# Two-layer diffusion trunk on one core: z projections inside the DeltaNet steps, transposed modulation rows, prompt state in a buffer of its own

## The chip, the cores and the metric

The kernel runs on one core of one Trainium2 chip, as one program. The metric is device time in microseconds (us). The kernel before takes 1793.92 us, the median of 3 runs (1790.57 to 1795.79).

## The reference, cut to what matters

All data are fp32. There are T = 384 tokens, 128 of a prompt and 256 of a sample, and a width of 1024. Layer 0 mixes the tokens with an RG-LRU (8 blocks of 128) beside a gated DeltaNet (8 heads of 128). Layer 1 is a gated linear attention, and both layers end in a mixture of 16 experts. The change lies in layer 0 and in its adaLN modulation:

```python
y_br, x_br, qkv, z, a_raw, b_raw = _split(h @ w_in, [...])
...
lru_out = (jax.nn.gelu(y_br.astype(F32)) * (h_f + h_b)).astype(h.dtype)
...
v_new = u_c - einsum(w_c, s)                            # one chunk of the delta rule
o = einsum(q_c * exp(gc_c), s) + einsum(qk_c, v_new)
s = s * exp(g_last) + einsum(k_dec, v_new)
...
gdn_out = _gated_rms_norm(o_f + _rev(o_b), z, gdn_norm_g)   # norm(o) * g * silu(z)
out = jnp.concatenate([lru_out, gdn_out], axis=-1) @ w_out
```

The z columns of the projection are not needed before the last line but one. The y columns are needed for the gelu that multiplies the LRU's output. Each layer's six modulation vectors are a product of silu(c) with an adaLN matrix. The prompt's final DeltaNet state is an output, and the sample starts from a cached state.

## The kernel before, in words

Instructions are written out by hand for each engine: `sp` issues nearly all loads, `pe` is TensorE, `act` ScalarE, `dve` VectorE and `pool` GpSimd. Each engine works its own list in order, and semaphores join them. Layer 0 is a loop over two head groups g (`HG`), four heads each.

**Projection blocks.** The weights of a group stream as 1 MB units through a ring of six slots (`group_unit`, L517 to L527). A unit holds two blocks of 128 output columns. `pe` runs 24 blocks b (from L714 on), 8 products of 128x128 by 128x384 each at L721, into bank 0 or 1 in turn. The order of the kinds is `KINDS = "kxqvzy"`: blocks 16 to 19 are z, 20 to 23 are y. Between the blocks stand the LRU's gates (`gates`, L661), transposes to token order (`to_tokens`, L684) and other small products.

`act` takes each block out of its bank (L1348 to L1365): copies for the convolution, Silu for z (L1361), Gelu for y (L1365). The y blocks alternate between two buffers `gy`, so from the third y block on the Gelu waits for `y_mixed`: `if b >= 22: act.wait_ge(y_mixed, g * 4 + (b - 21))`. Behind that, in the same pass of the loop, `act` has the LRU's square root (L1376, in `LRU_SCANS`) and gate functions (`lru_gates`, L1328 to L1338, in `LRU_GATES`).

`dve` runs the convolutions (L1841 to L1848), the LRU's factors (L1855 to L1858, in `LRU_FACTORS`) and scans (L1862 to L1875), a triangular solve of 31 columns spread over the passes (`SOLVE_AT`, two instructions each at L1937 and L1939), its transposes back (`small_back`, L1943 and L1944), and the product of the LRU with y (L1979), which signals `y_mixed`.

**DeltaNet steps.** When `act` has passed all blocks (`half_act`), `pe` makes six Gram tiles (L740), which `act` copies out (L1406, after `half_dve`). Three steps `stp` follow (L777 to L879). Each handles a forward and a backward chunk x, in banks 0 to 2 and 3 to 5. Their products come in this order: row broadcasts (L787), from step 1 on keys times state (L794), three levels of a block inverse (L807 and L819, L833 and L837, L845, then a turn at L852), a broadcast for the queries (L826), the new values (L862), the outputs (L871, L872) and the state update (L876). Between them `act` and `dve` copy, exponentiate and multiply tiles.

The remaining modulation units run between those products, into banks 6 and 7: four units ahead of L807 (`modulate_first`), then one ahead of L826, L845 and L852 each (`modulate_more`; two in step 2), 16 narrow products a unit at L601. A unit's row has to be turned into columns: `act` or `dve` copies the bank to `mrow1` (L1427, L2034), and `turn_rows` (L607) multiplies each stretch of 128 by a constant `fold` of two columns, 8 products after L807 and 6 (4 in step 2) ahead of L862. `modulation` (L1746) adds the bias. The opening does the same with 8 units and one `turn_rows` per two units, all four behind the last unit.

**State.** After step 0 `dve` copies the prompt's state into `S` (L2053). `sp` stores it, waits for the store (`state_saved`), loads the cached state into the same `S` (L535 to L537), and goes on with unit 23. `pe` waits for that load in step 1 at L794.

A group ends with the gated norm (L883, L1456, L1459, L2060 to L2065) and the next one begins.

## Time and profile before

| | us |
|---|---|
| median of 3 runs | 1793.92 |
| profiled execution, its own time | 1794.58 |
| its span, first to last instruction | 1792.7 |
| TensorE busy in the span | 1569.7 (88%) |
| VectorE, ScalarE, GpSimd busy | 525.9, 471.9, 146.3 |
| mean granted TensorE clock (1 is full speed) | 0.885 |

The profile records one execution. Times count from the start of its span. A matrix product in fp32 shows as two records, so a block of 8 products is x16 in a row. "Idle before" tells how long an engine had nothing to do before an instruction and what released it. The granted clock is 0.50 or 1.00 at any moment, and a stretch's value is the mean. Group 0 of layer 0 runs from about 60 to 386 us and group 1 repeats it 324 us later.

### The profile page before, as it was taken

The numbers are of one execution on the slowest core, as the hardware profiler recorded it, in microseconds if no ns is written. First come the engines' busy times: TensorE is split into PE (matmuls) and PEld (weight loads), VectorE is DVE, ScalarE is ACT, GpSimd is POOL, SyncE is SP. The second block draws the span as 40 slices with busy tenths as digits, with TensorE's granted clock in tenths as the row PEclk, the third lists the DMA queues.
The fourth block names the chain that finished last, engine by engine and source line by source line (L and its number), as shares of the span: only waits on it lengthen the run. The fifth ranks groups of instructions, "written<-read, shape, count | busy, mean of one in ns | idle before, by whom it ended". The sixth has DMA issues, their size and how long they took to land.

```text
span 1792.7 us, 19855 instructions
## 1 busy us (share of the span) xinstructions
PE 1569.7 (88%) x7352; PEld 931.4 (52%) x7352; DVE 525.9 (29%) x1292; ACT 471.9 (26%) x893; POOL 146.3 (8%) x188
## 2 busy tenths in 40 slices
PE   5798988979998897996999998499999879999974
PEld 3464566745556685545433333457776554333324
DVE  1657732335675232013000000263332330000002
ACT  1325532222454222022111111254331311111111
POOL 0000011200000111001000000103232010000001
PEclk8899966679998666997999999789999979999997
DMA  9121235232224463136699997600303557999962
GB/s 366 61 92 59 95 141 189 90 129 77 83 71 145 155 235 136 48 131 262 249 406 402 412 387 302 234 5 12 153 12 128 202 190 277 402 413 397 402 250 106
DMA packets 65334, 354.20 MB, mean 198 GB/s; under 512 B 7952, under 2 KB 8208, under 8 KB 28240
## 3 DMA queue, kind: packets, MB, share of 16 engines
q1 hardware_dynamic: 47888, 316.13, 45.0%
q10 hardware_dynamic: 13888, 24.13, 4.0%
q0 software_dynamic: 3456, 12.58, 1.9%
q8 instruction: 65, 1.06, 0.2%
q14 instruction: 37, 0.30, 0.1%
HBM read 331.30 MB, written 27.27 MB: 200 GB/s over the span
## 4 chain that ended last, share of the span: by engine, by line
PE 69%; DMA 10%; DVE 9%; ACT 5%; issue 4%; SPq 1%; ACTq 0%; POOL 0%; DVEq 0%; POOLq 0%
PE bank L721 9%; PE bank L962 8%; PE bank L980 5%; PE bank L1013 5%; PE bank L896 5%; DMA work<-ws 5%; DMA ring<-ws 4%; PE bank L1174 3%; PE bank L601 3%; PE bank L1025 3%; PE bank L1250 2%; PE bank L1185 2%; PE bank L607 2%; PE bank L950 2%; PE bank L826 1%
## 5 line engine op out<-in xcount | busy, mean ns | idle before, releaser
L721 PE MATMUL bank<-hT,ring 128*128 128x384 f32 x768 | 269.6, 509 | 16.6 <-issue 10.6
L721 PEld LDWEIGHTS bank<-hT,ring 128*128 128x128 f32 x768 | 150.5, 200 | 126.7 <-issue 26.8
L2195 DVE TENSOR_TENSOR work<-bank,work 128x512 f32<-128x512 f32 x12 | 8.3, 693 | 307.7 <-PE bank L962 307.7
L962 PE MATMUL bank<-work 128*128 128x512 f32 x192 | 91.5, 630 | 6.4 <-DMA work<-ws 6.1
L962 PE MATMUL bank<-ring,work 128*128 128x512 f32 x192 | 89.3, 618 | 8.5 <-DMA ring<-ws 8.5
L896 PE MATMUL bank<-mix,ring 128*128 128x384 f32 x256 | 85.0, 496 | 8.7 <-DVE mix L2065 8.7
L1174 PE MATMUL bank<-hT,ring 128*128 128x384 f32 x256 | 86.9, 500 | 2.0 <-ACT work L1579 1.4
L601 PE MATMUL bank<-ring,small 128*32 128x256 f32 x768 | 71.7, 529 | 18.1 <-DMA ring<-ws 18.1
L980 PE MATMUL bank<-work 128*64 128x512 f32 x320 | 75.5, 597 | 5.7 <-DMA work<-ws 5.7
L2197 DVE TENSOR_TENSOR work<-bank,work 64x512 f32<-64x512 f32 x20 | 13.7, 684 | 223.0 <-ACT work L1507 145.7
L896 PEld LDWEIGHTS bank<-mix,ring 128*128 128x128 f32 x256 | 49.6, 194 | 44.0 <-DVE mix L2065 9.3
L980 PE MATMUL bank<-ring,work 128*64 128x512 f32 x320 | 72.3, 596 | 0.0
L1174 PEld LDWEIGHTS bank<-hT,ring 128*128 128x128 f32 x256 | 49.8, 196 | 37.7 <-issue 2.8
L962 PEld LDWEIGHTS bank<-work 128*128 128x128 f32 x192 | 38.0, 201 | 58.4 <-issue 50.6
L962 PEld LDWEIGHTS bank<-ring,work 128*128 128x128 f32 x192 | 36.5, 196 | 59.7 <-issue 47.9
L1507 ACT ACTIVATE work<-bank 64x512 f32<-64x512 f32 x20 | 11.9, 597 | 206.0 <-PE bank L980 206.0
L1687 POOL DMA_INDIRECT mix<-y_slots,flag x12 | 12.0, 999 | 585.4 <-DMA y_slots<-work 582.4
L980 PEld LDWEIGHTS bank<-work 128*64 128x64 f32 x320 | 23.5, 137 | 56.4 <-issue 45.1
L601 PEld LDWEIGHTS bank<-ring,small 128*32 128x32 f32 x768 | 27.9, 141 | 47.6 <-issue 30.8
L980 PEld LDWEIGHTS bank<-ring,work 128*64 128x64 f32 x320 | 22.9, 137 | 48.2 <-issue 47.2
L1843 DVE SCALAR_TENSOR_TENSOR work<-work,small 128x387 f32<-128x387 f32 x64 | 45.5, 711 | 2.3
L1025 PE MATMUL bank<-work 128*64 128x512 f32 x160 | 39.9, 644 | 6.3 <-ACT work L1546 6.3
(382 smaller groups left out, 2438.4 us busy)
## 6 DMA issues: line engine op xcount, KB each, us to landing
ring<-ws SPq DMA_DIRECT2D x192, 1024.0 KB, 8.9
work<-ws SPq DMA_DIRECT2D x96, 1024.0 KB, 14.0
y_slots<-work ACTq DMA_DIRECT2D x24, 256.0 KB, 5.9
x_slots<-s_gla SPq DMA_DIRECT2D x22, 256.0 KB, 6.9
work<-x_slots ACTq DMA_DIRECT2D x40, 128.0 KB, 6.8
y_slots<-work ACTq DMA_DIRECT2D x40, 128.0 KB, 7.7
work<-x_slots ACTq DMA_DIRECT2D x16, 256.0 KB, 8.0
work<-lruw_in ACTq DMA_DIRECT2D x8, 256.0 KB, 2.7
```

Source lines behind the costliest of these rows:

```text
L601: last = mm(out[j:j + 32], cs[:, k, :], w[:, :, k, :], start=(k < 4), stop=(k >= 4))
L607: last = mm(out[:, 2 * m:2 * m + 2], rows[:, m * P:(m + 1) * P], cc("fold"), start=True, stop=True)
L721: last = mm(bank[b % 2][:, 0:T], w[:, b % 2, k, :], hT[:, k, :], start=(k == 0), stop=(k == KD - 1))
L896: last = mm(bank[m % 2][:, 0:T], w[:, k, :], mix[:, k, :], start=(k == 0), stop=(k == 2 * KD - 1))
L950: last = mm(bk[half][:, m * CAP:(m + 1) * CAP], htok[:, t, f * P:(f + 1) * P], sel[e][:, t, :], start=(t == 0), stop=(t == NT - 1))
L962: last = mm(bank[2 + kind][:], xg[p % 2][:, k, :], w[:, k % 4, :], start=(k == 0), stop=(k == KD - 1))
L980: last = mm(out, x[:, k % 4, k // 4, :], w[:, k % 4, :], start=(k == 0), stop=(k == KD - 1))
L1013: last = mm(bank[5 + half][:], hidT1[:, j * P:(j + 1) * P], w[:, j % 2, half * 512:(half + 1) * 512], start=(j == 0), stop=(j == 3))
L1025: last = mm(bank[5][half * NARROW:(half + 1) * NARROW], hidT1[:, j * NARROW:(j + 1) * NARROW], w[:, j % 2, half * 512:(half + 1) * 512], s ...
L1174: last = mm(bank[2 * i + m][:, 0:T], w[:, m, k, :], hT[:, k, :], start=(k == 0), stop=(k == KD - 1))
L1185: last = mm(bank[4 + t // 2][:, t % 2 * 256:t % 2 * 256 + 256], hT[:, k, t * P:(t + 1) * P], w[:, k, :], start=(k == 0), stop=(k == KD - 1))
L1843: link(STT(acc, x[:, n:n + 387], w[:, n:n + 1], acc, ALU.mult, ALU.add), g * CONV)
```

## The change

The order of the kinds becomes `"kxqvyz"`. Only 20 blocks (`AHEAD`) are projected ahead of the steps, the y blocks last; LRU gates 2 and 3 and the columns of the solve move up to fit 22 passes instead of 28 (`act`) and 26 (`dve`). The Gelu waits for `y_mixed` from block 18 on. The four z blocks run in the steps, into bank 7: block 0 in step 0 and block 2 in step 1 ahead of the outputs (`LATE_BLOCK`), block 1 in step 1 and block 3 in step 2 ahead of L833 (`EARLY_BLOCK`). `act` copies them out (`keep_late`), which after the second block of a unit frees its slot; one Silu over all four follows after the steps.

The Gram tiles no longer wait for `half_act` but for the last Gelu and the last gate tanh; their copies no longer wait for `dve` to be done. For that `xc` moves behind the area that Gs and Qs cover.

Modulation units run in pairs through bank 6 alone. `dve` transposes a pair's bank in blocks of 32x32 instead of a copy, and `turn_rows` needs four products with a constant of 32 columns. In the opening three of the four turns stand between the units. The prompt's state goes to `quad[x]["qe"]`, which step 0 leaves unused now, so that `S` is loaded as soon as the solve is done. The exponentials for the queries move ahead of other copies on `act`.

```diff
-KINDS = "kxqvzy"
+KINDS = "kxqvyz"
+AHEAD = 20
-LRU_GATES = (8, 12, 16, 19)
+LRU_GATES = (8, 12, 15, 18)
-SOLVE_AT = dict(zip(range(12, 22), ((0, 1), (1, 3), (3, 5), (5, 7), (7, 11), (11, 15), (15, 19), (19, 23), (23, 27),
-                                    (27, 31))))
+SOLVE_AT = dict(zip(range(12, 21), ((0, 1), (1, 3), (3, 5), (5, 9), (9, 13), (13, 17), (17, 21), (21, 26), (26, 31))))
...
+EARLY_BLOCK, LATE_BLOCK = {1: 1, 2: 3}, {0: 0, 1: 2}
...
+                sp.wait_ge(solved_done, g + 1)
+                sp.dma_start(S, s_gdn[g]).then_inc(state_loaded, 16)
...
                     sp.wait_ge(s_done, g * 4 + (d + 1))
-                    sp.dma_start(st_gdn[g, d], S[:, d]).then_inc(state_saved, 16)
-                sp.wait_ge(state_saved, g * 32 + 32)
-                sp.dma_start(S, s_gdn[g]).then_inc(state_loaded, 16)
+                    sp.dma_start(st_gdn[g, d], quad[d]["qe"]).then_inc(state_saved, 16)
...
             def turn_rows(out, rows, n):
 
-                for m in range(n):
-                    last = mm(out[:, 2 * m:2 * m + 2], rows[:, m * P:(m + 1) * P], cc("fold"), start=True, stop=True)
+                parts = rows[:, 0:n * P].rearrange("p (m q r) -> p m q r", q=4, r=32)
+                for q in range(4):
+                    last = mm(out[32 * q:32 * q + 32, 0:2 * n], cc("fold32"), parts[:, :, q, 0:2], start=True, stop=True)
...
-                pe.wait_ge(half_act, g + 1)
+                pe.wait_ge(proj_read, g * 24 + (AHEAD + 2))
+                pe.wait_ge(lru_tanh, g * 4 + 4)
...
+                def modulate_pair(stp, r):
+
+                    if r % 2:
+                        pe.wait_ge(mod_rows, g * 11 + (4 + 4 * stp + r))
+                    if r == 2:
+                        pe.wait_ge(mod_read, g * 6 + (2 + 2 * stp + 1))
+                    for j in range(2 * r, min(2 * r + 2, sum(STEP_UNITS[stp]))):
+                        modulate_unit(MOD_AT[(stp, j)], bank[6][:, j % 2 * 256:j % 2 * 256 + 256], range(KD))
...
+                    for k in range(KD):
+                        last = mm(bank[7][:, 0:T], w[:, i % 2, k, :], hT[:, k, :], start=(k == 0), stop=(k == KD - 1))
+                    last.then_inc(proj_done, 1)
...
-                    modulate_first(stp)
+                    modulate_pair(stp, 0)
...
-                    turn_first(stp)
+                    modulate_pair(stp, 1)
...
-                    modulate_more(stp, 0)
...
+                    turn_units(stp, 0)
+                    if stp in EARLY_BLOCK:
+                        late_block(EARLY_BLOCK[stp])
...
-                    modulate_more(stp, 1)
+                    modulate_pair(stp, 2)
...
-                    modulate_more(stp, 2)
+                    if stp < 2:
+                        modulate_pair(stp, 3)
...
-                    turn_second(stp)
...
+                    turn_units(stp, 1)
+                    if stp in LATE_BLOCK:
+                        late_block(LATE_BLOCK[stp])
...
-                            if b >= 22:
-                                act.wait_ge(y_mixed, g * 4 + (b - 21))
+                            if b >= 18:
+                                act.wait_ge(y_mixed, g * 4 + (b - 17))
...
+                def keep_late(i):
+
+                    act.wait_ge(proj_done, g * 24 + (AHEAD + i + 1))
+                    A(mix[:, g * 4 + (KD + i), :], bank[7][:, 0:T], ACT.Copy).then_inc(proj_read, 1)
+                    if i % 2:
+                        act.sem_inc(free[LATE_AT[i // 2] % RING], 1)
...
+                    V.transpose(mrow1[:, r % 2 * 512:r % 2 * 512 + n], bank[6][:, 0:n]).then_inc(mod_rows, 1)
```

## Rows read from the trace of the kernel before

**Rows 1.** The page, its parts 1 and 2: busy time, granted clock in 40 slices.
```profile
PE 1569.7 (88%) x7352; PEld 931.4 (52%) x7352; DVE 525.9 (29%) x1292; ACT 471.9 (26%) x893; POOL 146.3 (8%) x188
...
PEclk8899966679998666997999999789999979999997
```

**Rows 2.** Stretches of group 0: PE, PEld, DVE, ACT, POOL busy (instructions), clock, DMA, GB/s.
```profile
198.00:229.00 31.00, 30.78 (x96) 17.83 (x94) 28.52 (x64) 15.71 (x21) 0.00 (x0) 1.00 0.28 98
229.00:234.00 5.00, 0.27 (x1) 0.28 (x2) 3.32 (x6) 2.16 (x3) 0.00 (x0) 0.72 0.00 0
234.00:242.00 8.00, 7.37 (x48) 7.18 (x48) 1.28 (x3) 3.59 (x7) 4.04 (x4) 0.75 0.33 132
242.00:281.00 39.00, 38.37 (x336) 29.42 (x336) 11.78 (x33) 14.60 (x37) 6.28 (x6) 0.69 0.38 143
281.00:286.00 5.00, 0.00 (x0) 0.00 (x0) 0.76 (x3) 0.63 (x1) 2.43 (x3) 0.64 0.63 216
286.00:331.00 45.00, 44.83 (x352) 35.67 (x352) 11.87 (x36) 10.45 (x26) 5.67 (x5) 0.62 0.56 204
```

**Rows 3.** The same view, two shorter stretches of step 1 and of steps 1 to 2.
```profile
303.00:326.00 23.00, 22.90 (x134) 18.03 (x127) 4.28 (x13) 5.73 (x13) 4.63 (x4) 0.50 0.55 207
326.00:344.00 18.00, 18.00 (x224) 15.37 (x226) 9.81 (x31) 4.97 (x14) 4.08 (x4) 0.97 0.01 2
```

**Rows 4.** Timeline of TensorE: start, us, engine, line, operation, operands, count.
```profile
181.43 7.99 PE L721 MATMUL bank<-hT,ring 128*128 128x384 f32 x16
...
202.81 25.96 PE L721 MATMUL bank<-hT,ring 128*128 128x384 f32 x80
```

**Rows 5.** Timeline of VectorE; in brackets the idle time before.
```profile
197.48 0.96 DVE L1855 TENSOR_TENSOR work<-work 128x768 f32<-128x768 f32 x1 [7.14 <-ACT work L1338]
...
208.40 0.43 DVE L1937 TENSOR_TENSOR work<-work 128x256 f32<-128x256 f32 x1 [0.15 <-DVE mix L1875]
...
233.28 1.03 DVE L1979 TENSOR_TENSOR mix<-mix,work 128x384 f32 x2 [1.43 <-ACT work L1365]
...
246.40 1.29 DVE L2006 TENSOR_TENSOR work<-work 128x512 f32<-128x512 f32 x2 [0.98 <-ACT work L1423]
```

**Rows 6.** Timeline of ScalarE at the end of the projections.
```profile
209.94 1.05 ACT L1328 ACTIVATE work<-bank,small 128x384 f32<-128x384 f32 x2
...
214.46 1.29 ACT L1338 ACTIVATE work<-work,small 128x384 f32<-128x384 f32 x2
...
220.30 0.84 ACT L1376 ACTIVATE work<-work 128x768 f32<-128x768 f32 x1
231.46 1.28 ACT L1365 ACT_TABLE_LOAD   x1 [10.32 <-DVE mix L1979]
232.76 0.87 ACT L1365 ACTIVATE work<-bank 128x384 f32<-128x384 f32 x2
```

**Rows 7.** The chain that ended last, in the steps of group 0: start, us, what.
```profile
249.38 1.39 PE bank L807 x32
...
257.57 3.71 PE bank L826 x16
...
264.74 1.86 PE bank L601 x16
...
282.51 3.52 DMA work<-s_gdn
...
292.16 5.51 PE bank L601 x64
...
335.55 3.59 PE bank L601 x64
```

**Rows 8.** Ring loads from 300 to 345 us, issue to landing.
```profile
DMA to landing us min/median/max: 4.8/4.8/7.3
```

**Rows 9.** Groups of instructions by line, 242 to 369 us: busy us, mean ns, idle before.
```profile
L607 PE MATMUL bank<-cst,small 128*128 128x2 f32 x80 | 12.6, 286 | 0.3 <-DVE small L2036 0.2
```

**Rows 10.** The chain that ended last, in the opening.
```profile
31.61 5.45 PE bank L607 x32
```

More of the change, by code:

```diff
@@ L517, in group_unit @@
                 def group_unit(i):
[L518 to L523 removed]
+                    n, what = i % RING, GROUP_UNITS[i]
+                    if what[0] == "ab":
+                        unit = g * 24 + (UNIT0["ab"] + what[1])
+                    else:
+                        stp, j = what[1:]
                         unit = g * 24 + (UNIT0["ab"] + 12 + 4 * stp + j) if j < 4 else \
@@ L613, in _ @@
                 modulate(n, bank[i // 2][:, (i % 2) * 256:(i % 2) * 256 + 256], range(KD)).then_inc(free[n], 1)
-            for n in range(4):
-                pe.wait_ge(mod_rows, n + 1)
-                turn_rows(bank[7][:, 8 * n:8 * n + 8], mrow[:, 512 * n:512 * n + 512], 4)
+                if i % 2 and i > 1:
+                    turn_opening(i // 2 - 1)
+            turn_opening(3)
             def wait_h(n, k):
@@ L712, in small_tiles @@
                     last.then_inc(small_done, 1)
-                for b in range(24):
+                for b in range(AHEAD):
                     n = (b // 2) % RING
@@ L742, in _ @@
                             if c + n + h == 0:
[L743 removed]
+                                last.then_inc(free[(AHEAD // 2 - 1) % RING], 1)
                         last.then_inc(gram_done, 1)
@@ L1347, in _ @@
                 load_gate_weights(1)
-                for b in range(28):
-                    if b < 24:
+                for b in range(22):
+                    if b < AHEAD:
                         act.wait_ge(proj_done, g * 24 + (b + 1))
@@ L1423, in _ @@
                         A(q["L"], q["L"], ACT.Exp).then_inc(exp_done, 1)
-                    n = (STEP0[stp] + 3) % RING
-                    act.wait_ge(free[n], g * GROUP_USES[n] + (BASE["ab"][n] + 2 + (STEP0[stp] + 3) // RING))
-                    for n in range(2):
-                        last = A(mrow1[:, n * 512:(n + 1) * 512], bank[6 + n][:], ACT.Copy)
-                    last.then_inc(mod_rows, 1)
+                    if not stp:
+                        act.wait_ge(solved_done, g + 1)
+                        act.wait_ge(u_zero, g + 1)
+                        for x, c, q, bk in both:
+                            keep_diagonal(stp, x, c, q)
                     for x, c, q, bk in both:
@@ L1435, in _ @@
                         last.then_inc(level_kept, 1)
+                    if stp == 1:
+                        act.wait_ge(state_saved, g * 32 + 32)
+                    for x, c, q, bk in both:
+                        act.wait_ge(arg_done, g * 12 + (2 * q0 + 2 + x + 1))
+                        last = A(q["QK"], q["QK"], ACT.Exp)
+                        if stp:
+                            last = A(q["qe"].rearrange("p a b -> p (a b)"), bk[2][:], ACT.Exp)
+                        last.then_inc(exp_done, 1)
+                    if stp in EARLY_BLOCK:
+                        keep_late(EARLY_BLOCK[stp])
                     for x, c, q, bk in both:
@@ L1452, in _ @@
                         A(q["L"].rearrange("p a b -> p (a b)"), bk[1][:], ACT.Copy).then_inc(v_read, 1)
+                    if stp in LATE_BLOCK:
+                        keep_late(LATE_BLOCK[stp])
+                zs = mix[:, bass.ds(g * 4 + KD, 4), :]
+                A(zs, zs, ACT.Silu).then_inc(z_done, 1)
                 act.wait_ge(oms, g + 1)
@@ L1946, in small_back @@
                     dve.sem_inc(solved_done, 1)
-                for b in range(26):
+                for b in range(22):
                     if b - 1 in TOKENS_AT:
```

130 lines of the change are left out of this document (68 added, 62 removed).

## The prediction

> **What bounds the kernel now.** I read the page first: TensorE is busy for 88% of the span, but the granted clock falls to 0.6 and 0.7 in two places, which are the DeltaNet steps of the two groups [rows 1]. Next come the stretches of group 0 [rows 2]; group 1 repeats them 324 us later, so I work out one group and double it. At the end of the projections VectorE is the bound: from 198 to 229 us it is busy 28.5 of 31 us, and when TensorE has run out of blocks (229 to 234) it still works. TensorE gets its Gram tiles only then (234 to 242). In the steps TensorE itself is the bound: busy 38.4 of 39 us and 44.8 of 45, apart from a hole of 5 us at 281 to 286, the state's way out and in. So what leaves the projections counts only if VectorE also ends earlier, and what enters the steps counts in full. The steps also run half their time at the lower clock: 0.50 from 303 to 326, 0.97 from 326 to 344, with TensorE busy throughout in both [rows 3]. The low stretch begins with the narrow products (L807, L607, L819, L826) and ends in the dense ones (L862, L871).
>
> The profiled execution took 1794.58 us for a span of 1792.7, and lies 0.7 us above the median of 1793.92. A change of 0.3% (5.4 us) is about what a measurement of this kernel can tell from none.
>
> **The end of the projections.** Four z blocks leave, about 5.2 us each (five in 25.96, [rows 4]), 20.8 us of TensorE per group. VectorE has the same work to do, in another order, so its end moves only by its waits. Before, two waits matter: 7.1 us for ScalarE's gate functions and 1.4 us for the last Gelu; it ends at 234.3 [rows 5].
>
> After, the y blocks and their handshake stand among the last LRU heads, and three waits follow each other. (1) The third square root stands in ScalarE's list behind the Gelu of block 17. TensorE ends that block near 195 (block 16 from 181.4 takes 7.99, then one of 5.2 and a turn). Table load 1.28 and Gelu 0.44, then load 1.28 and root 0.84 [rows 6] give 198.8. VectorE, which before stood idle from 190.3, has only the factors (2.6) and two solve columns (four instructions of 0.43 with gaps, 1.8 [rows 5]) to do and is there at 194.7: a wait of 4.1. (2) In pass 18 ScalarE's Gelu needs `y_mixed`, VectorE's last work of that pass, and the gate functions of the fourth head stand behind that Gelu. VectorE needs those next, so it idles for load and Gelu (1.7) and the gate functions (209.94 to 215.75, 5.8 [rows 6]): 7.5. (3) The same in pass 19: Gelu 1.7 and root 2.1 while VectorE has nothing: 3.9. That makes 15.5 against 8.5: VectorE ends 7 us later, at 241.3.
>
> In return the Gram tiles, their copies and the first broadcasts lie under these waits. From VectorE's last product to its product L2006 the chain took 13.4 us (234.3 to 247.7 [rows 5]); without the 8 us of Gram tiles it is about 5.9. So L807 starts near 247.2 instead of 249.4 [rows 7]: 2.2 us gained for 20.8 removed. Ends: 0 if tables are reloaded once more for a tanh, 4 if Silu and Gelu share one. TensorE stands idle for nearly 20 us before the Gram tiles, which hides them even at the lower clock.
>
> **The steps, per group.**
> - Two units now stand behind L807 instead of ahead of it, where the wait for VectorE covered them: 1.86 each at the lower clock, up to that 3.7; I take 3.5.
> - The z blocks: nothing hides them, since at L833 and at L871 TensorE does not wait now. At the upper clock a block is 5.2; one that starts at the lower clock took 8.0 [rows 4]. The two ahead of L833 follow the broadcast L826 (3.7 for 16 records, low clock) and I take 7.6 each; the two behind L862 follow dense work, 5.6. Sum 26.4, ends 20.8 and 32.
> - A new wait: the slot of a z unit is freed only by `keep_late` after its second block, about 0.6 after the block, and SP loads the next unit there, 4.8 from issue to landing [rows 8]. That unit is the second of the pair behind L837, so 5.4 stand against L833 and L837 (3.5 at the low clock, 261.28 to 264.74 [rows 7]) and a unit, perhaps 3 us in all if the clock is up. 2.5 in step 1 and in step 2: 5.0, ends 0 and 6. Behind the waiting unit on TensorE stand L845 and everything after it.
> - The turns: 80 records of 12.6 us [rows 9] become 48 with 32 columns of weights. The nearest row is L807, 32 records in 1.39, 43 ns each; at today's 158 ns they would cost 7.6. I take 69 ns: minus 9.3, ends minus 5 and minus 10.5.
> - The state: the hole of 5.5 goes, since `S` is loaded behind the solve, some 40 us ahead of its use. So does the low clock after it: the 6.1 us from 286.0 to 292.2 halve, and four units cost 3.6 instead of 5.5 [rows 7], together 4.7. Minus 10.2. SP waits for the solve with units of step 0 behind it; they are needed 25 us later. The store stands ahead of a unit needed 20 us later.
> - The clock elsewhere: a dense z block in the low stretch should lift it for L833, L837 and a unit in steps 1 and 2, until the wait above drops it, and pairs instead of single units help a little: minus 8. Ends 0 and minus 16, half of the three low stretches of 20 to 23 us being about 32.
> - Without price: `dve` transposes 128x512 in place of copies (under 1 us each, VectorE busy 12 of 45 us; without that cover 0.3 each on the path); ScalarE's `keep_late` (0.5, what stands behind it waits for later products anyway); step 0 without the queries' exponentials; the final Silu (2.8 on ScalarE, idle ahead of L1456).
>
> Sum per group: -2.2 + 3.5 + 26.4 + 5.0 - 9.3 - 10.2 - 8.0 = +5.2. Two groups: +10.4.
>
> **The opening.** `turn_rows` costs 5.45 on the chain [rows 10]. Three of four turns go under the waits for loads; the last needs a transpose (0.9) and 0.5. Minus 4.0, ends minus 3 and minus 5.
>
> Total +6.4: 1801.0 against 1794.58, on the median's scale **1800**. Its own range is 1791 to 1810.
>
> **The rivals.**
> - **The clock comes up (other side).** In steps 1 and 2 the dense block at L833 ends the low stretch for good, and the late blocks keep the next start high. For it: 0.97 in the stretch after dense products [rows 3]. Against: single units do not lift it today, and the wait for the late unit makes a new hole right behind the block. From 5.2 a block instead of a mean of 6.6 (5.6 less) and 16 of relief instead of 8, a group comes to 5.2 - 13.6 = -8.4; total -20.8: 1773. It decides where the clock is at 1 from L833 to L862. The Trainium skill (TensorE: Matmul & The Clock Gate, Part 1) says that throttled is the default and activity releases it, which is this rival's rule; the trace agrees for dense products [rows 3] and does not show what a lone block does.
> - **The handshake costs nothing.** If ScalarE and VectorE are not alternating as I read it, waits (2) and (3), 11.4, vanish: a group at -6.2, total -16.4: 1778. Against it: the order in both lists is fixed, and [rows 5, 6] show exactly such a pair of waits at 231 to 233. The next bound would be TensorE.
> - **Blocks at the low clock.** All blocks at 8.0 (5.6 more) and no relief (8 more): a group at +18.8, total +33.6: 1827. For it: a 20 us idle stretch ahead of step 0 and new holes; against it: dense products raise the clock after some microseconds wherever they stand today.
>
> **How the numbers follow.** Forecast 0.42, the clock 0.25, the free handshake 0.10, low clock 0.23. The range of 1774 to 1822 leaves out about half of the clock rival below and a third of the last above. Faster by over 0.3%: 0.23 of the clock rival, 0.09 of the handshake, 0.01 of the forecast: 0.33. Slower: 0.21 of the forecast and 0.20 of the last: 0.41. Within: 0.26.
>
> **What would show it.** VectorE's last L1979 about 7 us later in its group, with idle stretches of 7 and 4 us ahead of the factors and the scan of the fourth head; TensorE idle for some 19 us before the Gram tiles; four blocks in the steps at 5 to 8 us each; a wait for a ring load behind L837 in steps 1 and 2; no wait at L794; the turns under 4 us a group. I am wrong if VectorE ends earlier than now, or if the granted clock over the steps rises from 0.6 and 0.7 to over 0.85.

## The result, and the profile after

The changed kernel takes 1774.64 us, the median of 4 runs (1771.55 to 1775.91), against 1794.19 for the kernel before beside it (1790.57 to 1795.79): a ratio of 0.9896, 95% interval 0.9874 to 0.9918. It is faster by 1.0%. The forecast of 1800 was wrong; the measured time lies at the low end of its range.

The page of the changed kernel's profiled execution (1771.55 us, span 1769.6), against [rows 1]: TensorE's busy time, then the granted clock in 40 slices.

```profile
PE 1513.1 (86%) x7288; PEld 883.3 (50%) x7288; DVE 534.9 (30%) x1304; ACT 471.6 (27%) x881; POOL 143.9 (8%) x184
...
PEclk8899878889985897997999999788999989999997
```

TensorE is busy for 57 us less, although it computes the same z. The two runs of 6s in the clock row are gone, for 7s and 8s and a single 5. The stretches of the steps say it in one number. Here are the two of the kernel before, from its first L807 to L2060 (columns as in [rows 2]: length, PE, PEld, DVE, ACT and POOL busy, clock, DMA share, GB/s):

```profile
249.31:368.70 119.39, 112.40 (x936) 90.34 (x932) 33.44 (x99) 30.91 (x72) 22.06 (x20) 0.67 0.46 177
573.61:693.00 119.39, 112.47 (x936) 91.07 (x932) 33.46 (x99) 30.91 (x72) 22.06 (x20) 0.67 0.61 225
```

The same two of the changed kernel, from its first L827 to L2110:

```profile
241.54:357.70 116.16, 110.36 (x996) 80.98 (x996) 38.64 (x106) 34.60 (x79) 22.17 (x20) 0.84 0.49 191
557.67:675.60 117.93, 112.04 (x996) 83.26 (x996) 38.65 (x106) 34.48 (x79) 22.20 (x20) 0.82 0.49 183
```

The steps took four z blocks in and became 3.2 and 1.5 us shorter. The forecast had them 7.4 longer. The granted clock in them rose from 0.67 to 0.84 and 0.82.

The rest of the gain lies ahead of the steps. The steps of group 0 begin 7.8 us earlier: 2.8 of it is the opening (the first projection block starts at 57.26 instead of 60.07), 5.0 the way from there to L827. From the end of group 0's steps to the start of group 1's it is 200.0 us instead of 204.9. So at the end of group 1's steps the changed kernel is 17.4 us ahead (675.6 against 693.0). The span differs by 23.1; the other 5.7 lie behind the steps, where next to nothing was changed. That last part takes 1090 to 1100 us in the traces of all kernels of this document, so a few us there say nothing.

What the projections do was read rightly. VectorE, timeline of the changed kernel, group 0 (start, us, line, idle before):

```profile
195.01 0.96 DVE L1909 TENSOR_TENSOR work<-work 128x768 f32<-128x768 f32 x1 [1.67 <-ACT work L1398]
...
215.18 0.96 DVE L1902 TENSOR_TENSOR work<-work 128x768 f32<-128x768 f32 x1 [7.60 <-ACT work L1363]
...
226.39 0.96 DVE L1909 TENSOR_TENSOR work<-work 128x768 f32<-128x768 f32 x1 [4.05 <-ACT work L1398]
...
237.05 0.56 DVE L2026 TENSOR_TENSOR mix<-mix,work 128x384 f32 x1 [0.23 <-DVE work L1991]
```

These are the three waits of the forecast, which had them at 4.1, 7.5 and 3.9. ScalarE's timeline shows their other end: it waits for VectorE's product before each Gelu, and the gate functions and the root stand behind that.

```profile
207.66 1.28 ACT L1387 ACT_TABLE_LOAD   x1 [12.68 <-DVE mix L2026]
208.95 0.49 ACT L1387 ACTIVATE work<-bank 128x384 f32<-128x384 f32 x1
...
222.41 1.28 ACT L1387 ACT_TABLE_LOAD   x1 [7.27 <-DVE mix L2026]
```

TensorE meanwhile stands idle for 18.80 us ahead of the Gram products and 4.05 ahead of the first step product:

```profile
195.04 10.49 PE L735 MATMUL bank<-hT,ring 128*128 128x384 f32 x32
224.32 8.57 PE L755 MATMUL bank<-work 128*128 128x128 f32 x48 [18.80 <-ACT work L1387]
...
241.54 1.19 PE L827 MATMUL bank<-work 32*128 32x32 f32 x16 [4.05 <-DVE work L2058]
```

The wait for a ring load is there too: the second modulation unit of the pair behind L859 goes into the slot of a z unit, which comes free late (in the following the late unit, and the wait for it). It is 2.13 us in the middle of that pair in step 1, and 2.15 in step 2:

```profile
285.42 6.97 PE L794 MATMUL bank<-hT,ring 128*128 128x384 f32 x16
...
294.37 1.07 PE L609 MATMUL bank<-ring,small 128*32 128x256 f32 x16
297.58 1.07 PE L609 MATMUL bank<-ring,small 128*32 128x256 f32 x16 [2.13 <-DMA ring<-ws]
298.58 2.77 PE L867 MATMUL bank<-work 64*128 64x64 f32 x16
```

L867 at 298.58 takes 2.77 for 16 records. The clock falls behind the wait, in step 1 and again in step 2 (stretches of the changed kernel, columns as above):

```profile
289.00:298.00 9.00, 6.87 (x59) 4.11 (x61) 0.83 (x2) 1.25 (x3) 2.48 (x3) 1.00 0.45 168
298.00:306.00 8.00, 8.00 (x60) 5.81 (x52) 1.17 (x2) 1.45 (x4) 0.00 (x0) 0.57 1.01 423
...
346.00:354.00 8.00, 7.53 (x50) 6.91 (x50) 0.51 (x2) 3.25 (x6) 0.00 (x0) 0.57 0.96 382
```

TensorE's groups by line in the steps of group 0, changed kernel (busy us, mean ns, idle before), against [rows 9]:

```profile
L794 PE MATMUL bank<-hT,ring 128*128 128x384 f32 x64 | 25.7, 562 | 0.0
L609 PE MATMUL bank<-ring,small 128*32 128x256 f32 x288 | 22.1, 450 | 4.3 <-DMA ring<-ws 4.3
...
L845 PE MATMUL bank<-work,cst 8*128 8x128 f32 x48 | 6.9, 299 | 0.0
...
L616 PE MATMUL bank<-small,cst 128*32 128x16 f32 (+2 forms) x48 | 1.7, 211 | 0.0
```

And the one line of the kernel before that answers to L845, in the same view:

```profile
L826 PE MATMUL bank<-work,cst 8*128 8x128 f32 x48 | 11.3, 426 | 0.0
```

The turns went from 12.6 to 1.7. The broadcasts (L826, now L845) are the same 48 records and went from 11.3 to 6.9: nothing in them was edited. That is the gain that the forecast lacks, and the experiments ask where it comes from.

For that, the following tables split TensorE's groups of this view into z blocks, modulation units, turns, and all the others ("other step products", the same instructions in every kernel), each summed over a group's steps and averaged over both groups. Records of different lines overlap, so the sums are some 11 to 12 us above the busy time of a stretch. The two groups of one execution differ by up to 5.6 us in the last column, so smaller differences between kernels count only where both groups agree.

| | stretch of the steps | z | units | turns | other step products |
|---|---|---|---|---|---|
| before | 119.4 | 0 | 24.2 | 12.8 | 87.7 |
| changed | 117.0 | 23.7 | 22.7 | 1.7 | 74.5 |

### The profile page after: what moved, and what is told of

Read it like the earlier page. It is cut to its first block, busy times and chain, and to the rows that moved or that the text cites. A ratio compares the mean times of both kernels' runs of the same rounds, so it can differ in the third digit from the quotient of the medians.

```text
span 1769.6 us, 19759 instructions
## 1 busy us (share of the span) xinstructions
PE 1513.1 (86%) x7288; PEld 883.3 (50%) x7288; DVE 534.9 (30%) x1304; ACT 471.6 (27%) x881; POOL 143.9 (8%) x184
## 4 chain that ended last, share of the span: by engine, by line
PE 66%; DMA 11%; DVE 11%; ACT 5%; issue 4%; SPq 1%; ACTq 0%; POOL 0%; DVEq 0%; POOLq 0%
PE bank L735 8%; PE bank L987 8%; DMA ring<-ws 6%; PE bank L1005 5%; PE bank L1038 5%; PE bank L921 5%; DMA work<-ws 5%; PE bank L1199 4%; PE bank L1050 3%; PE bank L794 3%; PE bank L609 2%; PE bank L1275 2%; PE bank L1210 2%; PE bank L975 2%; PE bank L652 1%
## 5 line engine op out<-in xcount | busy, mean ns | idle before, releaser
L735 PE MATMUL bank<-hT,ring 128*128 128x384 f32 x640 | 228.2, 515 | 15.6 <-issue 10.9
L735 PEld LDWEIGHTS bank<-hT,ring 128*128 128x128 f32 x640 | 126.2, 202 | 109.0 <-issue 27.7
L987 PE MATMUL bank<-work 128*128 128x512 f32 x192 | 87.2, 606 | 6.2 <-DMA work<-ws 6.0
L609 PE MATMUL bank<-ring,small 128*32 128x256 f32 x768 | 64.7, 482 | 27.4 <-DMA ring<-ws 27.4
L1199 PE MATMUL bank<-hT,ring 128*128 128x384 f32 x256 | 85.9, 496 | 2.1 <-ACT work L1624 1.4
L1005 PE MATMUL bank<-work 128*64 128x512 f32 x320 | 76.4, 597 | 5.0 <-DMA work<-ws 5.0
L987 PEld LDWEIGHTS bank<-ring,work 128*128 128x128 f32 x192 | 37.1, 199 | 62.4 <-issue 48.5
L1199 PEld LDWEIGHTS bank<-hT,ring 128*128 128x128 f32 x256 | 49.3, 194 | 37.3 <-ACT work L1624 2.5
L1005 PEld LDWEIGHTS bank<-work 128*64 128x64 f32 x320 | 24.2, 137 | 55.9 <-issue 43.7
L609 PEld LDWEIGHTS bank<-ring,small 128*32 128x32 f32 x768 | 25.4, 130 | 53.0 <-issue 24.6
L755 PE MATMUL bank<-work 128*128 128x128 f32 x96 | 16.1, 349 | 37.6 <-ACT work L1387 37.6
L794 PE MATMUL bank<-hT,ring 128*128 128x384 f32 x128 | 47.4, 527 | 0.0
```

Source lines behind the costliest of these rows:

```text
L609: last = mm(out[j:j + 32], cs[:, k, :], w[:, :, k, :], start=(k < 4), stop=(k >= 4))
L735: last = mm(bank[b % 2][:, 0:T], w[:, b % 2, k, :], hT[:, k, :], start=(k == 0), stop=(k == KD - 1))
L794: last = mm(bank[7][:, 0:T], w[:, i % 2, k, :], hT[:, k, :], start=(k == 0), stop=(k == KD - 1))
L987: last = mm(bank[2 + kind][:], xg[p % 2][:, k, :], w[:, k % 4, :], start=(k == 0), stop=(k == KD - 1))
L1005: last = mm(out, x[:, k % 4, k // 4, :], w[:, k % 4, :], start=(k == 0), stop=(k == KD - 1))
L1199: last = mm(bank[2 * i + m][:, 0:T], w[:, m, k, :], hT[:, k, :], start=(k == 0), stop=(k == KD - 1))
```

## Experiments: one part at a time

**The turns alone, undone.** The changed kernel, with the rows turned as before:

```diff
-                for q in range(4):
-                    last = mm(out[32 * q:32 * q + 32, 0:2 * n], cc("fold32"), parts[:, :, q, 0:2], ...)
+                for m in range(n):
+                    last = mm(out[:, 2 * m:2 * m + 2], rows[:, m * P:(m + 1) * P], cc("fold32", 0, 2), ...)
...
-                    V.transpose(mrow1[:, ...], bank[6][:, 0:n]).then_inc(mod_rows, 1)
+                    V.tensor_copy(mrow1[:, ...], bank[6][:, 0:n]).then_inc(mod_rows, 1)
```

> The changed kernel with the modulation rows turned as in the kernel before: the blocks are copied, and narrow products with a two-column selector turn them, at the changed kernel's places. The products themselves took 12.6 us of a group's steps before and take 1.3 us now, so 2 x 11.3 = 22.6 us come back whatever the clock does, and the opening's 2.7 us with them. First theory (the missed gain is the clock, and it stays up because the narrow turns are gone from the steps): another 5 us or more per group is lost with it, 1775 + 25 + 10 = about 1810 or more, and TensorE falls to the low clock again in steps 1 and 2 where the changed kernel runs at the high one. Rival (the dense z blocks lift the clock, whatever the turns are): the clock of steps 1 and 2 stays, about 1800. Second rival (filling the hole at the prompt's state keeps it up): also about 1800.

Measured: 1814.48 us, ratio to the kernel before 1.0115 (1.0068 to 1.0161). That is 40 us above the changed kernel, where the turns' own time in the steps is 2 x 12.5 = 25, and the opening at most 2.7. In its table the other step products rise from 74.5 to 79.6, the z blocks from 23.7 to 26.2 and the units from 22.7 to 24.2. Its groups by line in the steps of group 0 (z, turns, and the untouched broadcasts at 9.5 instead of 6.9):

```profile
L793 PE MATMUL bank<-hT,ring 128*128 128x384 f32 x64 | 26.6, 579 | 0.0
...
L615 PE MATMUL bank<-cst,small 128*128 128x2 f32 x80 | 15.2, 319 | 0.0
L844 PE MATMUL bank<-work,cst 8*128 8x128 f32 x48 | 9.5, 372 | 0.0
```

**The turns alone, done.** The kernel before with transposes and the 32-wide selector, nothing else:

```diff
-                    for n in range(2):
-                        last = A(mrow1[:, n * 512:(n + 1) * 512], bank[6 + n][:], ACT.Copy)
...
+                    for n in range(2):
+                        last = V.transpose(mrow1[:, n * 512:(n + 1) * 512], bank[6 + n][:])
```

> The kernel before with one part of the change alone: the modulation rows turned by transposes of VectorE and four narrow-by-32 selector products, opening included; z blocks, state and order of the units as before. Without any effect on the clock it gives 2 x 11.3 us of narrow products plus 2.7 us of the opening, about 25 us less what VectorE's two transposes between the first step products and the next cost: about 1770 to 1778. First theory (the narrow turns pull the clock down): more, 35 to 45 us, about 1750 to 1760, with the high clock through the second row of step products in steps 1 and 2. Rivals (z blocks or the state hole do it): no more than 25 us, and the low stretches stay where they are in the kernel before.

Measured: 1756.09, ratio 0.9786 (0.975 to 0.9823). This one part gains 37 us, nearly twice what the whole change gains. The first theory had 1750 to 1760. Its broadcasts, with no z block anywhere near:

```profile
L827 PE MATMUL bank<-work,cst 8*128 8x128 f32 x48 | 8.4, 343 | 0.0
...
L608 PE MATMUL bank<-small,cst 128*32 128x16 f32 (+2 forms) x48 | 1.6, 200 | 0.4
```

The turns' second price is shown from both sides: without them the other step products fall by 4.5 us a group (87.7 to 83.2), with them again they rise by 5.1. The groups of one execution agree in that (87.4 and 87.9 against 82.3 and 84.1; 72.2 and 76.8 against 80.3 and 78.8). But the clock still falls behind L820 in this kernel (0.93 from 289 to 293 us, 0.50 from 293 to 306, TensorE busy 12.96 of 13), so the turns are a part of the low stretches' cause and not all of it.

**The state alone.** The kernel before, with the prompt's state copied to `qe`, the cached state loaded behind the solve, and `qe` left out of step 0:

```diff
-                                V.tensor_copy(S[:, x].rearrange("p a b -> p (a b)"), bk[0][:])...
+                                V.tensor_copy(q["qe"].rearrange("p a b -> p (a b)"), bk[0][:])...
...
```

> The kernel before with the other part alone: the prompt's state is kept in the buffer of step 0's unused decayed queries, the state of the samples is loaded ahead, and step 0 leaves its unused exponential and product out, as in the changed kernel. The hole is 10.2 us per group, so without any effect on the clock 2 x 10.2 = 20 us: about 1774. Theory that the hole lets the clock fall: step 1 of both groups starts warm and gains some 4 to 8 us more per group, about 1760 to 1765. First theory (narrow turns) and the rival of the z blocks: about 1774, with the clock falling in step 1 as before.

Measured: 1774.98, ratio 0.9909 (0.9885 to 0.9933), a gain of 18 us where 20 were forecast. Nothing beyond the hole and the warm start behind it.

**All but z.** Both of these edits in the kernel before, z projected ahead as it was.

> The kernel before with both other parts of the change, the transposed turns and the state's buffer, and z projected ahead of the steps as before: all of the change but the move of z. If the parts add, 1756 - 18 = about 1738. That would put the move of the z blocks at 1775 - 1738 = 37 us of loss. If the filled hole also spares the low clock at the start of step 1, which the kernel with the transposes alone still shows (0.50 for nine us behind the hole), it comes to 1725 to 1732. If the move of z had given the changed kernel its high clock after all, this one would stay at 1750 or above.

Measured: 1738.33, ratio 0.9688 (0.9649 to 0.9726): the parts add (37.1 + 18.2 = 55.3, measured 54.2). Its steps:

```profile
245.58:340.70 95.12, 93.39 (x904) 72.98 (x900) 36.98 (x107) 26.70 (x64) 19.97 (x18) 0.73 0.55 218
545.28:640.30 95.02, 93.35 (x904) 73.34 (x900) 36.87 (x105) 26.70 (x64) 19.97 (x18) 0.73 0.73 275
```

So the move of the z blocks into the steps costs 1774.64 - 1738.33 = 36 us (35 if each is taken against the kernel before that ran beside it), with a clock of 0.84 against 0.73. A higher mean clock is no gain by itself: 24 us of dense products more run in that stretch.

## Experiments: what the z blocks do to the clock

**z blocks cut to one product of eight** (z isn't computed; waits, loads and copies stay):

```diff
-                    for k in range(KD):
-                        last = mm(bank[7][:, 0:T], w[:, i % 2, k, :], hT[:, k, :], start=(k == 0), stop=(k == KD - 1))
+                    last = mm(bank[7][:, 0:T], w[:, i % 2, 0, :], hT[:, 0, :], start=True, stop=True)
```

> The changed kernel in which each z block inside the steps is one product in place of its eight, so z isn't computed; every wait, load and copy stays. The blocks took 25.4 us in group 0 and 21.5 us in group 1; seven eighths of it is 41 us. First theory (the clock is held by the absence of the narrow turns, not by the blocks): 1775 - 41 = about 1734, with the clock of the step products as it is. Rival (the dense blocks hold the clock up for the products behind them): the products run longer, and only 15 to 30 us are gained, about 1745 to 1760, the low stretches coming up behind where the blocks stood.

Measured: 1732.22, ratio 0.9676 (0.9644 to 0.9708). The gain of 42 us is close to the first theory's 41, but partly by luck. The theory counted the z products alone, and this edit also takes the wait for the late unit away, 4.3 us a group in the changed kernel; the next section shows that this wait costs the products behind it more than its own length. So other step products of 71.8 (74.5 in the changed kernel) don't show that the long blocks do nothing for the clock.

```profile
238.61:332.20 93.59, 91.98 (x940) 68.14 (x940) 38.78 (x107) 34.47 (x79) 22.16 (x20) 0.80 0.57 222
528.71:622.30 93.59, 91.99 (x940) 68.09 (x940) 38.77 (x107) 34.45 (x79) 22.16 (x20) 0.80 0.60 225
```

**No z product at all** (h stands in for z):

```diff
-                    last = mm(bank[7][:, 0:T], w[:, i % 2, 0, :], hT[:, 0, :], start=True, stop=True)
-                    last.then_inc(proj_done, 1)
+                    pe.sem_inc(proj_done, 1)
```

> The changed kernel without any z product inside the steps (h stands in for z; copies, loads and waits stay). Counted are the step products other than modulation units, turns and z: 87.4 us busy per group before, 81.3 with both other parts in the kernel before, 72.2 and 76.8 in the changed kernel, 71.7 with the z blocks cut to one product. If the order of the modulation pairs holds the clock and the blocks do nothing for it, they stay at 70 to 74 without any block, and the four remaining products of z, 5.1 us per group, go: 1732 - 10 = about 1722. If even a short dense piece at the blocks' places lifts the clock, they go back to 78 to 82 and the time to 1735 to 1745.

Measured: 1735.41, ratio 0.9693 (0.9654 to 0.9733), no faster than with the short pieces, though 5.1 us of products a group are gone. The other step products rise to 77.8 and the stretches to 96.9 and 101.7 us:

```profile
242.50:339.40 96.90, 92.30 (x932) 70.01 (x932) 38.56 (x106) 33.95 (x79) 22.15 (x20) 0.76 0.59 230
538.53:640.20 101.67, 97.03 (x932) 74.19 (x932) 38.59 (x107) 33.82 (x79) 22.19 (x20) 0.71 0.57 215
```

Neither reading had both numbers right. The clock did go down, as the rival said, but this run changes two things: the wait for the late unit, which the kernel with the short pieces doesn't have, is back with 2.12 and 0.96 us in group 0 and 0.89 and 2.18 in group 1. So these two runs don't show by themselves what a block does for the clock. The kernel with the late unit shifted, in the next section, shows it for seven eighths of a block; how much the first eighth does stays open.

**The pair between the narrow rows moved behind both** (in the changed kernel):

```diff
-                    modulate_pair(stp, 1)
                     for x, c, q, bk in both:
...
+                    modulate_pair(stp, 1)
                     for x, c, q, bk in both:
                         if stp:
                             pe.wait_ge(r_done, g * 4 + (q0 - 2 + x + 1))
```

> The changed kernel with the second pair of modulation units put behind the second row of narrow step products (L839) in place of ahead of it; nothing else moves. If the dense pair between the two rows of 32-wide products holds the clock up, the clock falls in steps 1 and 2 at the broadcast behind it, as it does in the kernel before, and costs 3 to 5 us a step there, with 2 to 3 us a step for VectorE's copies that the pair covered: 1790 to 1805. If without the narrow turns the clock holds anyway, only the uncovered copies count, 6 x 2.6 = 16 us at most, less what the pair covers behind: 1775 to 1790, and the mean clock of the steps stays at 0.83.

Measured: 1775.08, ratio 0.9905 (0.9872 to 0.9938): no difference. My theory had at least 1790 and falls; whether the pair stands between L827 and L839 or behind them makes no difference to the time.

**That pair moved ahead of both** (in the kernel with the short z pieces):

```diff
                     modulate_pair(stp, 0)
+                    modulate_pair(stp, 1)
...
-                    modulate_pair(stp, 1)
```

> The kernel with the z blocks cut to one product, in which the second pair of modulation units stands ahead of the first row of narrow step products (L827), as four units stood in the kernel before, in a bank of its own; the other pairs stay. If the place of that pair between the rows of narrow products is what keeps the clock up, the other step products go from 71.7 us per group towards 81 and the time from 1732 to 1745 to 1752, less up to 3 us a group for the wait ahead of the first step that the pair then covers. If the pair's place doesn't matter (moving it behind both rows left the time of the changed kernel as it was), they stay at 70 to 74, and the time is 1726 to 1733.

Measured: 1729.2, ratio 0.9654 (0.9616 to 0.9691). The time alone says that the place doesn't matter. In the traces the other step products go from 71.8 to 77.1, the units inside the stretch from 25.3 to 22.0 (256 records instead of 288 lie in it), and the wait ahead of the first step product from 4.1 to 2.4 and 1.7. But the traced execution of the kernel with the short pieces is its fastest (1723.42 us), and the one of this kernel took 1731.41: the traces lie 8.0 apart, and the medians 3.0 apart the other way. So this run doesn't settle how much of the clock the pair holds.

All kernels of both sections, in us per group, mean of both groups:

| | time | steps | z | units | turns | other step products |
|---|---|---|---|---|---|---|
| before, state alone | 1774.98 | 109.2 | 0 | 22.7 | 12.6 | 84.5 |
| before, turns alone | 1756.09 | 103.4 | 0 | 22.2 | 1.7 | 83.2 |
| before, both | 1738.33 | 95.1 | 0 | 21.6 | 1.7 | 81.5 |
| changed, turns back | 1814.48 | 137.8 | 26.2 | 24.2 | 14.2 | 79.6 |
| changed, pair behind | 1775.08 | 118.1 | 24.5 | 24.5 | 1.6 | 73.1 |
| changed, z short | 1732.22 | 93.6 | 5.1 | 25.3 | 1.7 | 71.8 |
| the same, no z | 1735.41 | 99.3 | 0 | 26.5 | 1.6 | 77.8 |
| z short, pair ahead | 1729.2 | 96.4 | 5.1 | 22.0 | 1.7 | 77.1 |

The times are medians, and the other columns come from one traced execution each. Those with short z (1723.42) and with the pair behind (1767.29) lie 8 us under their medians.

## Experiments: what the move costs besides, and a faster version

**Four Gelu buffers.** ScalarE no longer waits for VectorE's product:

```diff
-                            if b >= 18:
-                                act.wait_ge(y_mixed, g * 4 + (b - 17))
-                            A(gy[b % 2], src, ACT.Gelu_apprx_tanh).then_inc(proj_read, 1)
+                            A(gelu[b - 16], src, ACT.Gelu_apprx_tanh).then_inc(proj_read, 1)
...
+        gelu = gy + [mrow1[:, 0:T], mrow1[:, 512:512 + T]]
```

> The changed kernel with four Gelu buffers in place of two (the two more lie in the modulation rows, which are idle in the projections), so that ScalarE no longer waits for VectorE's product before a Gelu. VectorE waited 1.67, 7.60 and 4.05 us per group for ScalarE's gate functions, which stood behind that wait. If the handshake is what the changed projections pay, the first step products start 8 to 13 us earlier per group: 1775 - 16 to 26 = 1749 to 1759, and a little less if a shorter idle of TensorE ahead of the Gram products lets the first step start warm. Rival: ScalarE itself is the bound there (its activations and table loads in a row), and VectorE's waits only change their name: 1768 to 1775.

Measured: 1748.17, ratio 0.9737 (0.9697 to 0.9777), 26 us below the changed kernel. The three waits added up to 13.3 us a group, and the first step product starts 12.75 us earlier (228.79 against 241.54). VectorE now sets that start without a wait for ScalarE longer than 1.6 us, and TensorE's idle time has moved:

```profile
207.63 7.25 PE L756 MATMUL bank<-work 128*128 128x128 f32 x48 [3.00 <-ACT small L1386]
...
228.79 1.19 PE L828 MATMUL bank<-work 32*128 32x32 f32 x16 [9.32 <-DVE work L2057]
```

**The late unit two places later in the ring.**

```diff
     _mod = [("mod", _s, j) for j in range(_a + _b)]
-    GROUP_UNITS += _mod + [("ab", u) for u in UNIT_OF[AHEAD // 2 + _s:AHEAD // 2 + _s + 1]]
+    if _s:
+        _mod[2:2] = [("ab", UNIT_OF[AHEAD // 2 + _s - 1])]
+    GROUP_UNITS += _mod
```

> The changed kernel with each late unit of z put two places later in the ring's order, so that the modulation unit six places behind it isn't needed before its slot comes free. TensorE waits 2.1 us for that unit in steps 1 and 2 of each group: 4 x 2.1 = 8.6 us less, about 1766. Rival: the ring's other loads take the wait over (each takes about 4.8 us, and SP issues in order): 1773 to 1777, with the wait at another unit.

Measured: 1756.17, ratio 0.9781 (0.9739 to 0.9824), 18 us below the changed kernel. The theory had 8.6, the rival that another load takes the wait over, and the trace shows something of both: the two waits a group inside the pair are gone, and one of 2.5 stands ahead of the z block of step 1. So only about 1.8 us of waiting a group went, and still the gain is twice the forecast. The other step products fall from 74.5 to 69.3 us a group. The four lines from L867 to L884 took 8.1 us behind the wait in the changed kernel (298.58 to 306.69); the same four take 5.1 here (302.39 to 307.52). The clock stays up through the place where it fell to 0.57:

```profile
289.00:311.00 22.00, 19.47 (x202) 13.76 (x195) 6.19 (x20) 7.11 (x16) 4.59 (x4) 1.00 0.67 266
```

This kernel also settles what the last section left open, because neither it nor the kernel with the short pieces waits behind the early z block. The same instructions of step 1, from the second level of the inverse behind that block to the new values (L857 to L886 here), with whole blocks and with one product of eight:

```profile
298.47:307.59 9.12, 9.12 (x116) 6.86 (x116) 2.00 (x4) 3.20 (x7) 0.74 (x1) 1.00 0.83 331
...
281.59:293.99 12.40, 12.40 (x115) 8.25 (x116) 2.00 (x4) 3.65 (x9) 3.92 (x4) 0.71 0.86 356
```

They take 9.12 us at a clock of 1.00 behind a whole block and 12.40 behind the short piece; in step 2 it is 8.66 and 12.08. Over a group, units and other step products take 90.7 us with whole blocks (94.0 and 87.3 in the two groups) and 97.0 with short pieces (in both). So the whole blocks do lift the clock for what stands behind them: their last seven eighths cost 20.6 us a group and give 6.3 back.

**Both edits together.**

> The changed kernel with four Gelu buffers and with the late units two places later in the ring, together. They measured 1748 and 1756 against the changed kernel's 1775. The theory that both are waits the move of z brought in (one at the projections' end, one in the steps) says they add: 1775 - 26 - 18 = about 1731. If the earlier steps only meet another limit, above all VectorE, which ends the projections without a wait already, or the ring's loads, which then have less time, it stays at 1740 to 1750.

Measured: 1735.34, ratio 0.9697 (0.9666 to 0.9727). They add within the runs' spread (1731 expected): 39 us together.

**Two blocks into TensorE's idle time.** With both edits, the first block goes right behind the projections, the second behind the first pair of step 0, and their unit is loaded ahead of the units of step 0:

```diff
+                late_block(0)
                 pe.wait_ge(proj_read, g * 24 + (AHEAD + 2))
                 pe.wait_ge(lru_tanh, g * 4 + 4)
...
                     modulate_pair(stp, 0)
+                    if not stp:
+                        late_block(1)
...
-EARLY_BLOCK, LATE_BLOCK = {1: 1, 2: 3}, {0: 0, 1: 2}
+EARLY_BLOCK, LATE_BLOCK = {2: 3}, {1: 2}
```

> As the kernel with both edits, and two of the four z blocks go where TensorE stands idle in that arrangement: the first right behind the last block of the projections (3.0 us of idle stood ahead of the Gram products), the second behind the first modulation pair of step 0 (9.3 us of idle stood ahead of the first step products); the other two stay in steps 1 and 2. If an idle TensorE under VectorE's work is the place where z costs nothing, two blocks of about 5.4 us a group leave the path, 2 x 10.7 = 21 us, and step 0 starts from a busy TensorE: 1731 - 21 = about 1710, 1700 to 1710 if the clock comes along. If VectorE's wait for the Gram products or ScalarE's two more copies take it back: 1720 to 1730.

Measured: 1711.89, ratio 0.9535 (0.9504 to 0.9566): 4.6% below the kernel before and 3.5% below the changed one. Timeline of TensorE in that kernel; the two L766 are the z blocks, and the first step product starts at 229.82, as it did without them:

```profile
205.41 5.32 PE L766 MATMUL bank<-hT,ring 128*128 128x384 f32 x16
210.57 5.52 PE L775 MATMUL bank<-work 128*128 128x128 f32 x48
...
220.62 5.43 PE L766 MATMUL bank<-hT,ring 128*128 128x384 f32 x16
229.82 0.77 PE L838 MATMUL bank<-work 32*128 32x32 f32 x16 [3.77 <-DVE work L2069]
```

So the two blocks cost nothing ahead of the steps. In the steps they are missed: in step 1, where no block stands ahead of the inverse any more, the products behind that place take 12.03 us instead of 9.13 (kernel with both edits), and in step 2, behind the block that stayed, 8.65.

```profile
275.18:287.21 12.03, 12.03 (x121) 8.44 (x116) 3.22 (x10) 4.82 (x10) 4.60 (x4) 0.73 0.94 362
316.42:325.07 8.65, 8.18 (x99) 6.44 (x100) 1.55 (x3) 3.20 (x7) 0.74 (x1) 1.00 0.50 179
```

The kernels of this section, in us per group as above:

| | time | steps | z | units | turns | other step products |
|---|---|---|---|---|---|---|
| four Gelu buffers | 1748.17 | 118.4 | 24.6 | 22.8 | 1.7 | 74.9 |
| late unit shifted | 1756.17 | 111.0 | 25.7 | 21.4 | 1.7 | 69.3 |
| both edits | 1735.34 | 109.3 | 26.1 | 20.5 | 1.7 | 68.2 |
| two blocks in idle time | 1711.89 | 100.0 | 10.9 | 23.4 | 1.6 | 73.5 |

The traced execution with both edits (1732.21) is that kernel's fastest, and the last one's (1718.89) its slowest.

## Why the prediction was wrong, step by step

The three parts of the sum against the runs (us, whole program):

| part | forecast | measured, from |
|---|---|---|
| turns, with the opening | -22.6 | -37.1 (turns alone) |
| state | -20.4 | -18.2 (state alone) |
| move of z | +49.4 | +36.3 (changed less all but z) |
| sum | +6.4 | -19.0 (the change as a whole: -19.6) |

- **The step that failed first is "The turns: ... minus 9.3".** It priced 80 narrow records by their own time alone. Their own time was a little under-priced (12.8 to 1.7 is 11.1 a group), and the opening over-priced (the mean-square products start 2.6 us earlier, at 34.34 instead of 36.92, not 4.0). What the term put at nothing is that the same narrow products also lower the clock of their neighbours: 4.5 to 5.1 us of other step products and about 2 of units a group. The prediction had read the row: it says that the low stretch begins with L807, L607, L819 and L826, and it left the price of that out of the term that removes L607.
- **"So L807 starts near 247.2" was too late.** The forecast of VectorE's waits was right to 0.2 us in two of three, and the first was 1.67 instead of 4.1. From VectorE's last product to the first step product it took 3.9 us (237.6 to 241.5), not 5.9 (13.4 less 8 is 5.4 already), with the exponential's table load already made at 233.55. Against the kernel with all but z the steps start 4.0 us earlier in group 0, and the stretch from group 0's steps to group 1's is 4.6 shorter; the forecast had 2.2. (In the seven traces whose kernels share these projections the steps start between 238.5 and 243.3 us, so the 4.0 is good to about 2.)
- **The z blocks were sized about right.** 25.7 and 21.7 us a group, forecast 26.4 with ends 20.8 and 32; at 5.4 to 7.9 us each. The waits for the late unit are 4.3 a group, forecast 5.0. The two units behind L807, priced at 3.5, came to 1.1 a group (21.6 to 22.7). With the end of the projections these small errors, nearly all to one side, make the 13 us by which the move of z was over-priced.
- **"The clock elsewhere, minus 8"** came out at 81.5 - 74.5 = 7.0 a group for the move of z, so the size was right. The cause as stated is borne out as well: where no wait follows, the products behind a whole early block take 9.12 us at a clock of 1.00, behind a short piece 12.40 at 0.71, and 12.03 at 0.73 where no block stands. The wait behind the early block, which the term named too, takes about 5 of it away (69.3 without that wait). The pairs' new order is in the 7.0 as well; its share stays open, since no run changes it alone.
- **The state** was right within the runs' spread, though "together 4.7" is 5.0 by its own terms (half of 6.1, and 5.5 less 3.6).
- **The rivals.** "The clock comes up" gave 1773 and met the result by luck. A whole block does end the low stretch, but not for good: in the changed kernel the clock is low again behind the wait that follows (0.57 from 298 to 306 us), as the prediction held against this rival, and the relief was 7.0 a group, near the forecast's 8 and not 16. The rest of the gain came from the turns, to which the rival charges nothing of the clock, and from the small terms above. By its terms the turns alone would have gained the forecast's 22.6 us; they gained 37.1, without a z block in the steps. "The handshake costs nothing" is refuted by the two waits and by the 26 us that four buffers return. "Blocks at the low clock" happened only to two blocks in group 0, 6.97 and 7.85 us.
- **The signs named ahead** held: the idle stretches of 7.6 and 4.05, 18.80 ahead of the Gram products, blocks of 5 to 8, a wait for a ring load in steps 1 and 2, no wait at L814 (L794 before), turns under 4 us. The counter-sign, a clock of the steps over 0.85, was just not reached (0.84, 0.82), and the time fell all the same.

In the prediction the Trainium skill (TensorE: Matmul & The Clock Gate, Part 1) stood with the rule that activity releases the throttle; the Trainium skill also says there that the gate is set by how busy TensorE has been recently. The rows here agree for dense products: the clock was 1.00 for 9.12 us behind a whole z block. They don't agree if "busy" is read as the profile's busy time: 12.96 of 13 us were busy at 0.50 in the kernel with the turns alone. Here the measurement decides: the profile's busy share alone didn't tell whether the clock was up.

## What to carry to other kernels

Price an instruction on TensorE twice: by its own time, and by what the untouched products around it take at the granted clock that it leaves behind; a group view with the same instructions side by side shows the second price directly. Work that is moved onto the path of the busiest engine belongs into that engine's idle time first: two of the four z blocks left the path there, for 23 us, and the waits that the move had brought in were worth 39 us, as much as the move had cost. When a change has several parts, run each alone: here one part gained 37 us, another 18, and the move of z lost 36. And when a trimmed kernel seems to show that the trimmed part did nothing, look what left with it: here a wait left with the long blocks, and hid that they lift the clock.

## What the runs showed of the hardware that was not expected

- The place of a pause on TensorE counted for more than its length. 2.1 us inside a pair of modulation units, with small products behind it, cost another 3.0 us in the next four lines; a pause of 2.5 ahead of a z block made that block 7.1 instead of 5.4 (at 310.31 in the kernel with the late unit shifted), 1.7 more. The same block without a pause took 5.4 in the changed kernel. One pause a group ahead of a block in place of two inside pairs gave 18 us over the program.
- The clock fell in stretches without any pause: 12.96 of 13 us busy at 0.50 behind the two rows of 32-wide products in the kernel with the turns alone. A whole z block of 5.43 us behind such rows was followed by 9.12 us at 1.00, and one product of it (1.65 us) by 12.40 us at 0.71.
- A table load on ScalarE took 1.28 us and the activation behind it started 0.01 us later (207.66 to 208.95). The Trainium skill (ScalarE: Activation LUTs, What ACT_TABLE_LOAD costs) adds about 1.38 us of drain to each; no such time shows in these rows, which agree with its 1283 ns for the load alone.
